# Six further slots for the weight stream in the middle of a trunk layer

## The chip, the cores and the metric

The kernel runs on all 8 cores of one Trainium2 chip. The cores don't talk to each other: each computes the output of its own 32 tokens of 256, and streams all weights from HBM for itself. The time is that of the slowest core, in microseconds (us) on the device.

## The reference, cut to what is computed

```python
h = layer_norm(x, ln_in_g, ln_in_b)                       # 256 tokens, width 2048
z = h @ w_in                                              # u_ssm | c_q | c_kv | k_r | g_attn | g_ssm
q = rms_norm(c_q, q_norm_g) @ w_uq                        # 16 heads, 128 + 64 rotated
kv = rms_norm(c_kv, kv_norm_g) @ w_ukv
attn = chunk_causal_attention(q, k, v)
y = gelu(s5_ssm(u_ssm, ...))                              # diagonal state space model
ssm = y * sigmoid(y @ w_glu)
merged = sigmoid(g_attn) * (attn @ w_proj_attn) + sigmoid(g_ssm) * (ssm @ w_proj_ssm)
h = layer_norm(ALPHA * h + merged @ w_out, ln_mix_g, ln_mix_b)
# PEER: 8 heads choose 16 of 16384 experts each, by product keys
s = einsum(h @ w_peer_q, sub_keys); expert, gate = top 16 of the sums of two top 16s
y = einsum(gate * gelu(einsum(h, peer_u[expert])), peer_v[expert])
out = layer_norm(ALPHA * h + y, ln_ffn_g, ln_ffn_b)
```

All of it is float32.

## The kernel before

**The stream.** All dense weights are cut into 123 units, numbered from 0 in the order of use. A unit is a tile of 128 partitions by 2048 numbers, 1 MB (`kr`, unit 51, is half of that). Their order is written out by hand in `PLAN`, which `schedule()` turns into `STEPS`; it is also the order in which TensorE works, with the small steps (folds, transposes, SSM steps, attention) in between. The stages that matter here, by units: the gates, `ssm` and `q_lat` come first; `kv` is units 39, 42, 46 and 49; `q_rope` 47 and 48; `q_nope` 50 and 52 to 54; `kr` 51; `q_abs` and `glu` 55 to 62; `proj_s` and `value` 63 to 74; `proj_a` 75 to 90; `out` 91 to 106; `peer` 107 to 122.

**The ring.** Units land in eight slots `ring0` to `ring7` of 8 KB in each partition. SyncE (SP) issues the transfers in order (L396, `kr` on L394). Unit u goes to slot u % 8, and before it is issued SP waits until unit u - 8 is used (`s_used`, counted by the last matmul of each unit). TensorE waits for a unit's landing (`s_land`), multiplies (L1094 for the projections, L1106 and L1116 for `ssm` and `kv`, L1126 for `kr`, L1088 for `value`) and counts it as used.

**The memory in question.** The SSM keeps `powers` (32 KB in each partition, from 96 KB on), `u` (8 KB from 128 on) and `bbT` (8 KB from 136 on). TensorE reads `powers` and `u` last in the eighth `carry` (L1196), which stands right behind unit 42, and `bbT` in the fourth `bu` (L1219), behind unit 47. The six tiles `extra0` to `extra5` lie over the same 48 KB: `extra0` to `extra3` over `powers`, `extra4` over `u`, `extra5` over `bbT`. Before, only the gathers use them.

**The end.** After the last `out` unit come a layer norm, its transposition (`h_T`), its repetition over the partitions (`h_rep`, a small transfer `gains` behind it), the `peer` units, and on VectorE the choice of experts (`choose`). When the first indices are there, GpSimd (POOL) issues 64 gathers of 1 MB each (L649), over fourteen slots: the six extras, then the ring in the order in which the last stream units leave it. VectorE multiplies the gathered rows of `peer_u` (L1023), TensorE those of `peer_v` (L1367). ScalarE (ACT) issues some transfers on a queue of its own: `keysT`, 1 MB, and small constants.

## Time and profile before

| | us |
|---|---|
| median of 3 timed runs (lowest, highest) | 636.66 (635.37, 636.93) |
| the profiled execution's own time | 632.52 |
| its span on the slowest core, core 3 | 630.6 |
| spans of the eight cores | 618.6 to 630.6 |

| engine, slowest core | busy us | share |
|---|---|---|
| TensorE, matmuls | 414.5 | 66% |
| VectorE | 221.7 | 35% |
| GpSimd | 207.4 | 33% |
| ScalarE | 80.4 | 13% |
| DMA | 200.89 MB, mean 319 GB/s | |

The profile is of one execution. Its windows give, for a stretch of the span, the busy time of each engine, TensorE's granted clock (1.0 is full speed) and what the core's 16 DMA engines did. The chain of waits follows the work that ended last back from the end: a DMA piece in it runs from the issue of a transfer to its landing, and the next piece is what waited for it.

### The profile page before, as it was taken

The numbers are of one execution on the slowest core, as the hardware profiler recorded it, in microseconds if no ns is written. First come the engines' busy times: TensorE is split into PE (matmuls) and PEld (weight loads), VectorE is DVE, ScalarE is ACT, GpSimd is POOL, SyncE is SP. The second block draws the span as 40 slices with busy tenths as digits, with TensorE's granted clock in tenths as the row PEclk, the third lists the DMA queues.
The fourth block names the chain that finished last, engine by engine and source line by source line (L and its number), as shares of the span: only waits on it lengthen the run. The fifth ranks groups of instructions, "written<-read, shape, count | busy, mean of one in ns | idle before, by whom it ended". The sixth has DMA issues, their size and how long they took to land.

```text
span 630.6 us, 5635 instructions; the slowest of 8 cores (618.6 to 630.6 us)
## 1 busy us (share of the span) xinstructions
PE 414.5 (66%) x2152; PEld 158.4 (25%) x2152; DVE 221.7 (35%) x564; ACT 80.4 (13%) x152; POOL 207.4 (33%) x240
## 2 busy tenths in 40 slices
PE   0899999999999797995765657664104404503664
PEld 0534443465554334360100002332000000000000
DVE  7920100145349902000000011568999172073002
ACT  3600201113010353110010002101100000000000
POOL 0399998300005610000000000032466484286210
PEclk9988888887789989796667557776555555555555
DMA  8999996999988999999999999999999999999992
GB/s 256 340 341 343 301 335 218 304 334 340 348 247 249 298 325 337 281 340 338 343 342 345 331 349 335 348 340 327 335 342 342 338 342 322 342 340 338 341 342 85
DMA packets 28172, 200.89 MB, mean 319 GB/s; under 512 B 3273, under 2 KB 3529, under 8 KB 3826
## 3 DMA queue, kind: packets, MB, share of 16 engines
q1 hardware_dynamic: 18576, 132.10, 63.2%
q0 software_dynamic: 9216, 67.11, 31.3%
q10 hardware_dynamic: 354, 1.32, 0.7%
q8 instruction: 17, 0.28, 0.2%
q14 instruction: 9, 0.07, 0.0%
HBM read 200.26 MB, written 0.26 MB: 318 GB/s over the span
## 4 chain that ended last, share of the span: by engine, by line
PE 35%; DMA 31%; DVE 13%; POOL 11%; issue 8%; SPq 1%; ACT 1%; DVEq 0%; POOLq 0%; ACTq 0%
DMA ring<-in_stream 26%; PE bank L1094 9%; PE bank L1106 9%; POOL ring L649 6%; DVE junk L1023 5%; POOL extra L649 4%; PE bank L1116 3%; DMA extra<-in_experts_v,idx 2%; DMA ring<-in_experts_v,idx 2%; PE bank L1196 2%; DVE z_own L827 2%; PE bank L1088 1%; PE bank L1181 1%; PE bank L1265 1%; PE bank L1281 1%
## 5 line engine op out<-in xcount | busy, mean ns | idle before, releaser
L649 POOL DMA_INDIRECT extra<-in_experts_u,idx x18 | 27.7, 1540 | 212.0 <-DVEq L1012 186.7
L1367 PE MATMUL bank<-ring,wd 128*32 128x512 f32 x160 | 38.5, 1055 | 48.3 <-DMA ring<-in_experts_v,idx 48.3
L1106 PE MATMUL bank<-ring,hT 128*128 128x512 f32 x128 | 67.4, 691 | 1.2 <-DMA ring<-in_stream 1.2
L1094 PE MATMUL bank<-ring,hT 128*32 128x512 f32 x416 | 64.5, 733 | 5.0 <-DMA ring<-in_stream 5.0
L1367 PE MATMUL bank<-extra,wd 128*32 128x512 f32 x96 | 23.2, 1060 | 64.1 <-DMA extra<-in_experts_v,idx 64.1
L1023 DVE SCALAR_TENSOR_TENSOR junk<-ring,h_rep 128x2048 f32<-128x2048 f32 x14 | 32.1, 2292 | 41.6 <-DMA ring<-in_experts_u,idx 40.5
L1023 DVE SCALAR_TENSOR_TENSOR junk<-extra,h_rep 128x2048 f32<-128x2048 f32 x18 | 41.2, 2291 | 8.3 <-DMA extra<-in_experts_u,idx 7.5
L649 POOL DMA_INDIRECT ring<-in_experts_v,idx x20 | 36.5, 1825 | 22.2 <-issue 20.4
L1094 PE MATMUL bank<-ring,mixT 128*32 128x512 f32 x128 | 28.8, 990 | 20.2 <-DMA ring<-in_stream 20.2
L1106 PEld LDWEIGHTS bank<-ring,hT 128*128 128x128 f32 x128 | 27.5, 219 | 37.7 <-issue 36.7
L1094 PE MATMUL bank<-ring,attT 128*32 128x512 f32 x128 | 24.9, 882 | 14.8 <-DMA ring<-in_stream 14.8
L1116 PE MATMUL bank<-ring,hT 128*128 128x512 f32 x64 | 34.2, 696 | 0.0
L630 POOL TENSOR_TENSOR xs<-z_own,turns 128x512 f32<-128x512 f32 x4 | 5.1, 1274 | 85.0 <-DVE z_own L827 85.0
L911 DVE TENSOR_SCALAR u<-bank,early 128x512 f32<-128x512 f32 x4 | 2.8, 746 | 85.2 <-PE bank L1106 85.2
L649 POOL DMA_INDIRECT ring<-in_experts_u,idx x14 | 16.0, 1145 | 30.8 <-issue 27.3
L649 POOL DMA_INDIRECT extra<-in_experts_v,idx x12 | 19.8, 1653 | 18.9 <-issue 16.5
L1367 PEld LDWEIGHTS bank<-ring,wd 128*32 128x32 f32 x160 | 4.1, 140 | 82.7 <-DMA ring<-in_experts_v,idx 55.2
L1367 PEld LDWEIGHTS bank<-extra,wd 128*32 128x32 f32 x96 | 2.5, 140 | 84.8 <-issue 31.6
L770 DVE TENSOR_TENSOR ssm_m<-bank,bb_rows 128x512 f32<-128x512 f32 x16 | 10.3, 686 | 35.9 <-PE bank L1196 35.8
L1094 PEld LDWEIGHTS bank<-ring,hT 128*32 128x32 f32 x416 | 13.2, 123 | 33.7 <-issue 25.8
L1196 PEld LDWEIGHTS bank<-u,powers 128*128 128x128 f32 x128 | 17.7, 223 | 4.3 <-issue 2.2
L1116 PEld LDWEIGHTS bank<-ring,hT 128*128 128x128 f32 x64 | 13.7, 220 | 18.2 <-issue 18.1
(286 smaller groups left out, 562.0 us busy)
## 6 DMA issues: line engine op xcount, KB each, us to landing
ring<-in_stream SPq DMA_DIRECT2D x122, 1024.0 KB, 18.2
x<-in_x SPq DMA_DIRECT2D x2, 1024.0 KB, 8.1
bc_in<-in_ssm_bc SPq DMA_DIRECT2D x1, 1024.0 KB, 15.0
keysT<-in_keysT ACTq DMA_DIRECT2D x1, 1024.0 KB, 11.2
ring<-in_kr SPq DMA_DIRECT2D x1, 512.0 KB, 3.9
ring<-in_experts_v,idx POOLq DMA_INDIRECT x20, 15.2
extra<-in_experts_u,idx POOLq DMA_INDIRECT x18, 14.9
out<-res SPq DMA_DIRECT2D x1, 256.0 KB, 2.0
```

The source lines that it names most:

```text
L649: pool.indirect_dma_start(out=slot(g)[:], out_offset=None, in_=a["experts_" + w], in_offset=at_).then_inc(s_gath[g % SLOTS], 16)
L770: last = dve.tensor_tensor(m[c], v, b, ALU.mult)
L827: last = dve.tensor_tensor_scan(z_own[:, s, ri, :], r, m0[:, k, ri, :], begin[:, ri, s:s + 1], ALU.mult, ALU.add)
L1023: dve.scalar_tensor_tensor(junk[:], slot(g)[:], 1.0, h_rep[:], ALU.mult, ALU.mult, accum_out=dot[:, b, i // 4, i % 4:i % 4 + 1]).then_inc( ...
L1088: last = pe.matmul(o[:, v], olT[:, p, TO * h:TO * (h + 1)], w[:, 512 * j + P * n:512 * j + P * (n + 1)], start=p == n == 0, stop=p == part ...
L1094: last = pe.matmul(o, source[stage](k), w[:, 512 * j:512 * (j + 1)], start=p == 0, stop=p == parts - 1)
L1106: last = pe.matmul(o[t][:], hT[:, 4 * p + j, t * P:(t + 1) * P], w[:, 512 * j:512 * (j + 1)], start=p == 0 and j == 0, stop=p == 3 and j == 3)
L1116: last = pe.matmul(kvb[t][:], hT[:, 4 * p + j, t * P:(t + 1) * P], w[:, 512 * j:512 * (j + 1)], start=p == 0 and j == 0, stop=p == 3 and j ...
L1181: last = pe.transpose(turn_bank(k)[:, n * P:(n + 1) * P], powers[:, 2 * k + n // 2, n % 2, :], ident)
L1196: last = pe.matmul(o[:, 64 * n:64 * (n + 1)].rearrange("p (a h) -> p a h", a=TT), powers[:, s, n % 2, :], u[:, :, 32 * s:32 * (s + 1)], st ...
L1265: pe.matmul(o, qaT[:, c, w], ckvT[:, c, :], start=c == 0, stop=False)
L1367: last = pe.matmul(acc[0][TO * c:TO * (c + 1), :], wd[b % 2][:, i, :], slot(g)[:, 512 * c:512 * (c + 1)], start=False, stop=n == PAIRS * P ...
```

## The change

The number of slots for the stream grows from 8 to 14 for part of the time. A table, `HOME`, is worked out when the kernel is built and gives each unit its slot; `UNIT_BEFORE` gives the unit that was in that slot before. From unit 51 (`MORE_FROM`) to unit 110 (the unit before `MORE_UNTIL`, the first of the second `peer` block) a unit goes to an unused extra tile, or, when there is none, to that of all fourteen slots whose unit is oldest. From unit 111 on only the eight ring slots are taken. The extras are entered by units 51 to 56.

A first use of `extra0` to `extra4` waits for all eight carries (`s_carry`), that of `extra5` for all four `bu` (`s_bu`); these waits stand in SP's queue in place of the wait for the unit eight before. Each slot has a landing semaphore of its own. The gathers take the extras first and then the ring slots in the order of their last units, 115 to 122; each of the first fourteen gathers now waits for its slot's last unit (107 to 110 for the first four, 97 and 98 for the next two). On TensorE, the first two small results wait for all of `hT`, and the first `q_nope` unit for `q_lat_T`.

```diff
+LAST_CARRY = next(n for n, s in enumerate(STEPS) if s == ("carry", SC - 1))
+MORE_FROM = sum(s[0] == "unit" for s in STEPS[:LAST_CARRY]) + RING
+MORE_UNTIL = UNIT[("peer", 1, 0)]
+
+def homes():
+    last, slots, before = [None] * SLOTS, [], []
+    for u in range(NUNIT):
+        fresh = [n for n in range(SLOTS) if last[n] is None and (n < RING or MORE_FROM <= u < MORE_UNTIL)]
+        used = sorted((last[n], n) for n in range(RING if not MORE_FROM <= u < MORE_UNTIL else SLOTS)
+                      if last[n] is not None)
+        n = fresh[0] if fresh else used[0][1]
+        slots.append(n)
+        before.append(last[n])
+        last[n] = u
+    order = sorted(range(RING, SLOTS)) + sorted(range(RING), key=lambda n: last[n])
+    return slots, before, order, last
+
+HOME, UNIT_BEFORE, GATHER_HOME, LAST_UNIT = homes()
+NTH_AT = [HOME[:u + 1].count(HOME[u]) for u in range(NUNIT)]
...
-        s_land = [sem(f"unit_landed{i}") for i in range(RING)]
+        s_land = [sem(f"unit_landed{i}") for i in range(SLOTS)]
...
+        slots = [*ring, *extra]
+        def unit_slot(u):
+            return slots[HOME[u]]
+        def landed(u):
+            return s_land[HOME[u]], 16 * NTH_AT[u]
         def slot(g):
-            n = g % SLOTS
-            return extra[n] if n < MORE else ring[(NUNIT + n - MORE) % RING]
+            return slots[GATHER_HOME[g % SLOTS]]
...
-                if u >= RING:
-                    sp.wait_ge(s_used, u - RING + 1)
+                if UNIT_BEFORE[u] is not None:
+                    sp.wait_ge(s_used, UNIT_BEFORE[u] + 1)
+                elif HOME[u] == SLOTS - 1:
+                    sp.wait_ge(s_bu, EIGHTS)
+                elif HOME[u] >= RING:
+                    sp.wait_ge(s_carry, SC)
...
-                    sp.dma_start(ring[u % RING][:], a["stream"][n]).then_inc(s_land[u % RING], 16)
+                    sp.dma_start(unit_slot(u)[:], a["stream"][n]).then_inc(s_land[HOME[u]], 16)
...
-                elif g >= MORE:
-                    pool.wait_ge(s_used, NUNIT - RING + (g - MORE) + 1)
+                else:
+                    pool.wait_ge(s_used, LAST_UNIT[GATHER_HOME[g]] + 1)
...
                 if USE[use] >= 2:
                     pe.wait_ge(*emptied(SMALL[USE[use] - 2]))
+                else:
+                    pe.wait_ge(s_hT, KC)
...
-            needs = {("q_rope", 0): emptied(("q_lat_T", 0)), ("glu", 0): (s_y, 1), ("proj_s", 0): (s_ssm, 1),
+            needs = {("q_rope", 0): emptied(("q_lat_T", 0)), ("q_nope", 0): emptied(("q_lat_T", 0)),
+                     ("glu", 0): (s_y, 1), ("proj_s", 0): (s_ssm, 1),
...
-                        pe.wait_ge(s_land[u_count % RING], 16 * (u_count // RING + 1))
+                        pe.wait_ge(*landed(u_count))
```

SP's queue around unit 51, before. The names are the slot, with its number first, and the source; the first row is unit 49, so the third is `kr`, unit 51.

```order
L396 DMA ring1_50<-in_stream 128x2048 [waits unit_used]
L396 DMA ring2_51<-in_stream 128x2048 [waits unit_used]
L394 DMA ring3_52<-in_kr 128x1024 [waits unit_used]
L396 DMA ring4_53<-in_stream 128x2048 [waits unit_used]
L396 DMA ring5_54<-in_stream 128x2048 [waits unit_used]
L396 DMA ring6_55<-in_stream 128x2048 [waits unit_used]
L396 DMA ring7_56<-in_stream 128x2048 [waits unit_used]
L396 DMA ring0_49<-in_stream 128x2048 [waits unit_used]
L396 DMA ring1_50<-in_stream 128x2048 [waits unit_used]
```

The same nine units, 49 to 57, with the change.

```order
L432 DMA ring1_50<-in_stream 128x2048 [waits unit_used]
L432 DMA ring2_51<-in_stream 128x2048 [waits unit_used]
L430 DMA extra0_72<-in_kr 128x1024 [waits carry_made]
L432 DMA extra1_73<-in_stream 128x2048 [waits carry_made]
L432 DMA extra2_74<-in_stream 128x2048 [waits carry_made]
L432 DMA extra3_75<-in_stream 128x2048 [waits carry_made]
L432 DMA extra4_76<-in_stream 128x2048 [waits carry_made]
L432 DMA extra5_77<-in_stream 128x2048 [waits bu_made]
L432 DMA ring3_52<-in_stream 128x2048 [waits unit_used]
```

The order of the units is the same; units 51 to 56 moved from ring slots to the extras, their waits from the used count to `s_carry` and `s_bu`, and unit 57 goes to `ring3`, which unit 43 leaves.

POOL's queue at the start of the gathers, before:

```order
L649 DMA extra0_72<-in_experts_u,idx_160 128x2048 [waits indices_ready]
L649 DMA extra1_73<-in_experts_u,idx_160 128x2048
L649 DMA extra2_74<-in_experts_u,idx_160 128x2048
L649 DMA extra3_75<-in_experts_u,idx_160 128x2048
L649 DMA extra4_76<-in_experts_u,idx_160 128x2048
L649 DMA extra5_77<-in_experts_u,idx_160 128x2048
L649 DMA ring3_52<-in_experts_u,idx_160 128x2048 [waits unit_used]
L649 DMA ring4_53<-in_experts_u,idx_160 128x2048 [waits unit_used]
```

And with the change:

```order
L685 DMA extra0_72<-in_experts_u,idx_160 128x2048 [waits unit_used,indices_ready]
L685 DMA extra1_73<-in_experts_u,idx_160 128x2048 [waits unit_used]
L685 DMA extra2_74<-in_experts_u,idx_160 128x2048 [waits unit_used]
L685 DMA extra3_75<-in_experts_u,idx_160 128x2048 [waits unit_used]
L685 DMA extra4_76<-in_experts_u,idx_160 128x2048 [waits unit_used]
L685 DMA extra5_77<-in_experts_u,idx_160 128x2048 [waits unit_used]
L685 DMA ring7_56<-in_experts_u,idx_160 128x2048 [waits unit_used]
L685 DMA ring0_49<-in_experts_u,idx_160 128x2048 [waits unit_used]
```

The extras now have a wait for their last stream units, and the ring slots are entered at `ring7`, which unit 115 leaves, where before it was `ring3`, left by the same unit.

## Rows read from the trace of the kernel before

**Rows 1.** The page: span, and DMA in 40 equal slices (tenths busy; GB/s).

```profile
span 630.6 us, 5635 instructions; the slowest of 8 cores (618.6 to 630.6 us)
...
DMA  8999996999988999999999999999999999999992
GB/s 256 340 341 343 301 335 218 304 334 340 348 247 249 298 325 337 281 340 338 343 342 345 331 349 335 348 340 327 335 342 342 338 342 322 342 340 338 341 342 85
```

**Rows 2.** Windows: stretch; PE, PEld, DVE, ACT, POOL busy; clock, DMA share, GB/s.

```profile
140.00:170.00 30.00, 30.00 (x147) 17.29 (x146) 12.44 (x24) 5.16 (x11) 0.00 (x0) 0.78 1.00 340
...
180.00:297.50 117.50, 100.06 (x781) 48.70 (x780) 44.12 (x135) 28.32 (x51) 21.17 (x22) 0.90 0.95 305
297.50:373.50 76.00, 47.27 (x200) 6.46 (x200) 1.38 (x2) 3.07 (x4) 0.00 (x0) 0.59 1.00 341
373.50:430.00 56.50, 34.82 (x202) 14.70 (x202) 27.66 (x126) 9.48 (x22) 6.74 (x7) 0.71 0.99 340
430.00:617.00 187.00, 65.86 (x280) 10.85 (x280) 91.33 (x148) 5.27 (x13) 93.34 (x57) 0.51 0.99 338
```

**Rows 3.** The chain of waits, 270 to 393 us: start, duration, what.

```profile
270.62 7.53 PE bank L1088 x125
...
279.36 18.14 DMA ring<-in_stream
297.54 1.98 PE bank L1094 x8
299.53 22.72 DMA ring<-in_stream
...
373.53 1.98 PE bank L1094 x8
...
384.37 5.68 DMA gains<-in_ln_ffn
...
392.13 1.87 PE bank L1094 x8
```

**Rows 4.** SP's waits, 160 to 280 us: in total, times, longest.

```profile
SPq L396 <- PE bank L1116: 39.9, 4, 12.6
```

**Rows 5.** SP's issue of unit 50, its landing after issue, issue of unit 51.

```profile
179.96 0.33 SPq L396 DMA_DIRECT2D ring<-in_stream  x1
...
DMA to landing us min/median/max: 5.4/5.4/5.4
...
183.25 0.33 SPq L394 DMA_DIRECT2D ring<-in_kr  x1
```

**Rows 6.** Timeline of TensorE: the eighth carry and the fourth `bu`.

```profile
179.75 2.25 PE L1196 MATMUL bank<-u,powers 128*128 128x64 f32 x16
...
196.82 1.16 PE L1219 MATMUL bank<-u_blk,bbT 128*128 128x128 f32 x8
```

**Rows 7.** SP's issues of units 56, 57, 62, 71 and 76.

```profile
199.04 0.33 SPq L396 DMA_DIRECT2D ring<-in_stream  x1
...
206.07 0.33 SPq L396 DMA_DIRECT2D ring<-in_stream  x1
...
222.70 0.33 SPq L396 DMA_DIRECT2D ring<-in_stream  x1
...
255.71 0.33 SPq L396 DMA_DIRECT2D ring<-in_stream  x1
...
267.77 0.33 SPq L396 DMA_DIRECT2D ring<-in_stream  x1
```

**Rows 8.** The transfer of keysT: duration of its issue in ns, start.

```profile
L541 ACTq DMA_DIRECT2D keysT<-in_keysT x1: 348/348/348, 222.4 to 222.4; - x1
```

**Rows 9.** Timeline of POOL: the first gather.

```profile
410.70 1.12 POOL L649 DMA_INDIRECT extra<-in_experts_u,idx  x1 [186.70 <-DVEq L1012]
```

**Rows 10.** Windows of core 0, with the columns of rows 2.

```profile
core 0 of [0, 1, 2, 3, 4, 5, 6, 7], span 629.6 us
...
180.00:297.50 117.50, 99.89 (x784) 48.01 (x783) 44.14 (x135) 28.16 (x51) 21.21 (x22) 0.90 0.91 305
```

More of the change, by code:

```diff
@@ L393, in _ @@
                 elif stage == "kr":
-                    sp.dma_start(ring[u % RING][:, 0:KC * ROPE], a["kr"]).then_inc(s_land[u % RING], 16)
+                    sp.dma_start(unit_slot(u)[:, 0:KC * ROPE], a["kr"]).then_inc(s_land[HOME[u]], 16)
                 else:
-                    sp.dma_start(ring[u % RING][:], a["stream"][n]).then_inc(s_land[u % RING], 16)
+                    sp.dma_start(unit_slot(u)[:], a["stream"][n]).then_inc(s_land[HOME[u]], 16)
                     n += 1
@@ L1073, in _ @@
                     stage, b, p = rest
-                    w = ring[u_count % RING]
+                    w = unit_slot(u_count)
                     if stage in ROWS:
@@ L1102, in _ @@
                             pe.wait_ge(s_turned, SC)
-                        pe.wait_ge(s_land[u_count % RING], 16 * (u_count // RING + 1))
+                        pe.wait_ge(*landed(u_count))
                         for t in range(TT):
@@ L1112, in _ @@
                             pe.wait_ge(s_cread, 4)
-                        pe.wait_ge(s_land[u_count % RING], 16 * (u_count // RING + 1))
+                        pe.wait_ge(*landed(u_count))
                         for t in range(TT):
@@ L1121, in _ @@
                         o = next_small((stage, b, p))
-                        pe.wait_ge(s_land[u_count % RING], 16 * (u_count // RING + 1))
+                        pe.wait_ge(*landed(u_count))
                         for k in range(KC):
```

## The prediction

> **What bounds the kernel now.** I read the slices of the page first [rows 1]. Each slice is 15.8 us. The DMA digit is 9 nearly everywhere, and from the eighteenth slice to the last but one the DMA moves 322 to 349 GB/s. TensorE is busy for 47 of the 76 us between 297.5 and 373.5 [rows 2]. So the second half is bound by bytes. The dents are what a better stream could win: slices 12 and 13 (247 and 249 GB/s), 14 and 15 (298, 325) and 17 (281). The windows say the same in stages [rows 2]: 340 GB/s in 140 to 170 us, 305 between 180 and 297.5, then 341, 340 and 338 to the end of the gathers. The chain of waits [rows 3] shows where TensorE stops being the limit: from 279.4 us on its pieces are transfers of the stream (18.14 us, then 22.72 and two of some 23.5 us), with a 2 us piece of TensorE between two of them. The stream's order gives names to these landings: 373.53 is the last `out` unit, 106, and since each piece spans the eight slots of the ring, the ones before are units 98, 90 and 82 (landed 297.5).
>
> Why does the DMA dent? SP's queue waits [rows 4]: the stream's issues wait for matmuls, 39.9 us in four waits on line 1116 alone (the `kv` units). A slot is refilled only when TensorE has used it, and TensorE, held by those units and by the attention's serial steps, gets through the units up to 279 us slowly. Unit 50 is issued at 179.96 and lands 5.4 us later, at 185.4; `kr`, unit 51, is issued at 183.25 [rows 5]. With an empty queue a transfer takes 5.4 us from issue to landing; in the queue it takes 3.1 us of the line. So the loss is both the wait and the restart after it.
>
> The Trainium skill, page "DMA: Bandwidth & Descriptors", section "Anatomy of one DMA", puts about 2 us of fixed cost on a transfer beside its bytes, some 4.4 us for 1 MB alone. The trace has 5.4 us alone and 3.1 us queued, so it agrees that the fixed part hides behind a queue that isn't empty and not otherwise.
>
> **The change, part by part.** Nothing is removed or added in bytes or matmuls; what moves is when SP may issue.
>
> 1. Units 51 to 55 (`kr`, three of `q_nope`, the first `q_abs`) go to fresh slots as soon as the eighth carry is done. Its last matmuls end at 179.75 + 2.25 = 182.0 [rows 6]. Before, unit 51 was issued at 183.25 and the later ones one by one behind TensorE, unit 56 at 199.04 [rows 5, 7]. Now five are queued at about 182.1 to 183.5, 4.5 MB-units or 14 us of transfers, behind unit 50 which is unchanged and lands at 185.4. They cover until 185.4 + 4.5 x 3.12 = 199.4.
>
> 2. Unit 56 goes to the slot over bbT and waits for the fourth `bu`, 196.82 + 1.16 = 198.0 [rows 6]. SP's queue is in order, so units 57 and later stand behind this wait. An empty queue needs about 1.9 us before bytes flow again (5.4 us less about 3.1, less rounding), so bytes of 56 flow at 199.9, against 199.4 when unit 55 is done. The price is 0 to 1 us; I take 0.5.
>
> 3. From unit 57 on a slot is the one used 14 units ago (12 to 14 by the table). When 56 is out, at 198.3, units 43 to 48 have been used or are being used (199.0), so six more issues follow within a microsecond. I followed the rest with the use times of before: unit 63 needs unit 49, used at 206.1, when 57 lands and 58 to 62 are queued; unit 68 needs unit 54, used at 222.7, when 63 to 67 are still queued, 15 us; unit 77 needs unit 63, used at 255.7, while 72 to 76 are still to land, 15 us; unit 82 needs unit 68, used at 267.8, with 76 to 81 to land (the times are those at which SP issued eight slots further on before [rows 7]). The queue doesn't run empty in any of them.
>
> So between the landing of unit 50 and that of unit 82 the DMA works without a gap on 31 units of 1 MB, half a unit of `kr`, and keysT, 1 MB, which is issued at 222.4 by ScalarE and takes its share [rows 8]: 32.5 units. Per unit: (373.53 - 297.54) / 24 = 3.17 us from the chain [rows 3], or 1.049 MB / 341 GB/s = 3.08 us from the windows [rows 2]; I take 3.12. That is 32.5 x 3.12 = 101.4 us, and 0.5 us for the restart: unit 82 lands at 287.3 instead of 297.5, **10.2 us earlier**. With 3.17 and a full microsecond for the restart it is 8.5 us, with 3.08 and none 12.0. A second way: 180 to 297.5 carries 305 GB/s x 117.5 us = 35.8 MB, which at 341 take 105.1 us, so 12.4 us are lost there, and 2.0 of them (the empty line until 50 is issued and flows) stay: 10.4.
>
> Does TensorE follow? Up to unit 76 it isn't limited by landings: the last of the serial work ends with `value` and its fold, 270.62 + 7.53 and on to 279.3 [rows 3], and its inputs only land earlier. So it reaches unit 75 at 279.4 as before, and finds units 75 to 79 landed (75 at 287.3 - 7 x 3.12 = 265.5). A unit costs it at most the 1.98 us of the chain's row, against 3.12 for the DMA: 279.4 + 1.98k meets 265.5 + 3.12k at k = 12, so the backlog is gone by about 304 us. From there on it waits for the stream as before, and unit 106 lands 10.2 us earlier.
>
> The ring must not stop the stream meanwhile: unit 89 would flow at about 306 and needs unit 75 used, about 282. There are 24 us to spare, so even a serial part that ran some microseconds later would cost nothing at the end.
>
> 4. Behind unit 106 come norm, h_T, h_rep, the `peer` units, the selection, and the gathers. The chain from 373.53 to the first gather at 410.70 [rows 9] is 37 us, and in it the line has 16 `peer` units of 1 MB, 50 us. It stays full with the eight slots of before (340 GB/s in 373.5 to 430). The change gives this stage four units more in the queue and no more bytes, so its length stays. The gathers are at 338 GB/s for 187 us [rows 2]; they have the same 14 slots in an equivalent order of release, and all of them shift by 10.2 us. The new wait of the first six gathers is for units up to 110, used before unit 111, whose matmuls start at 392.13 [rows 3]; the first index came at 410. It costs nothing.
>
> 5. New waits on TensorE (the first two small results wait for all of hT, `q_nope` for qlT): both were done long before, or stood under an earlier wait in the same queue. Nothing.
>
> **Other cores.** Core 0, with 629.6 us as near the end as any, moves 305 GB/s in the same stretch, as core 3 does [rows 2, 10], so it gains alike; the shortest core is at 618.6 [rows 1] and doesn't set the end.
>
> **Sum.** I round the 10.2 to 10.0, since the ends lean a little down. The slowest core's 630.6 becomes 620.6 in its trace, the profiled run's 632.5 becomes 622.5. The three timed runs have a median of 636.7, 4.1 above the profiled one; the same step from there gives **626.7 us**.
>
> **Rivals.**
>
> A. *The supply is shared, and the idle time was lent.* If a neighbouring core moved faster while this one had its dents, then filling all dents at once slows all. With 3.26 us for a unit in the 32.5 units the stage takes 106 us and the gain falls to about 5.5 us: 631 us. Against it: core 0 and core 3 have their dents in the same stretch [rows 2, 10], and the stages without dents lie together at 338 to 341 GB/s. The Trainium skill, page "HBM Reference", section "Specifications (TRN2)", says that two cores share a domain, about 358 GB/s each with both streaming and about 425 for one alone. No window here shows the 425, which would appear if a partner's pause were being used. Chance 0.10.
>
> B. *The gain is given back.* The released time would be lost again if TensorE, not the stream, set the end of `out`. It has 32 units from 75 to 106; at 1.98 us each, 279.4 + 63.4 = 342.8, and the stream ends at 363.3. It would take 2.9 us a unit to lose everything, which nothing here shows. Or the slots do not do what they say: if the fourth `bu` came 10 us late, SP would stand and unit 56 with all behind it. Nothing that the change touches delays `bu`. Time 634.8 to 638. Chance 0.05.
>
> C. *Slower: a deep queue slows transfers.* From about 285 to 363 us SP is now 13 units ahead instead of 7. Should a unit cost 3.65 us there instead of 3.12, 24 units cost 12.7 us, more than the gain of 10: 639 us. The point from which this is a loss is 3.54 us. For it speaks only that this trace never has 13 in the queue. Against it: at the start some eleven transfers are out at once, and slices 2 to 4 move 340 to 343 GB/s [rows 1]; and the small gains transfer behind eight queued units took 5.68 us [rows 3], so a backlog doesn't hold up other queues. Chance 0.03.
>
> **How the numbers follow.** The forecast has 0.82, A 0.10, B 0.05, C 0.03. The forecast's own range is 636.7 - 12 to 636.7 - 8.5, and 1.2 us each way for the run's own spread (635.4 to 636.9): 623.5 to 629.4. To hold 8 in 10 I extend it over A, to 632.5. Measurements of this kernel can tell 0.3%, 1.9 us, from nothing: faster by more holds the forecast and A, 0.92; within it most of B, 0.05; slower C, 0.03.
>
> **What would show it.** Right: 180 to 280 us at about 335 GB/s or more without a dent below 300; unit 82's landing near 287; the first gather near 400.5; TensorE's part to 279 unchanged; 341 GB/s after that. The step on the restart is wrong if the line is empty for over 1 us near 199. Rival A shows as a full DMA share with under 325 GB/s from 200 to 280, B as idle DMA between 280 and 365 or a first gather at 410, C as a full share below 300 GB/s from 290 to 360. What would make the prediction wrong most easily is a smaller gain through slower transfers, not a stall.

## The result, and the profile after

| | before | with the change |
|---|---|---|
| median of 12 timed runs, us (lowest, highest) | 637.04 (635.37, 640.58) | 633.08 (630.69, 635.31) |
| the profiled execution's own time | 632.52 | 632.53 |
| its span on the slowest core | 630.6, core 3 | 630.6, core 1 |

The ratio is 0.9934, with a 95% interval of 0.9911 to 0.9957: 4.0 us faster. (Ratios, here and below, leave out executions in which one half of the cores ran slower at a lower clock, so they can differ a little from the quotient of the medians.) The forecast was 10.0 us less, 626.7 us, and its range ended at 632.5: the direction held and the size did not. The two profiled executions end at the same time. Their medians don't, so one of them is not typical of its kernel, and the experiments had to say which.

First the windows of core 3 with the change, with the stretches and columns of [rows 2].

```profile
core 3 of [0, 1, 2, 3, 4, 5, 6, 7], span 627.0 us
...
180.00:297.50 117.50, 103.54 (x802) 50.77 (x800) 44.12 (x135) 28.75 (x52) 21.19 (x22) 0.93 0.96 320
297.50:373.50 76.00, 45.00 (x199) 6.11 (x198) 4.01 (x9) 2.68 (x4) 0.00 (x0) 0.57 1.00 341
373.50:430.00 56.50, 36.40 (x204) 14.78 (x204) 29.83 (x141) 10.30 (x24) 7.33 (x8) 0.68 1.00 330
430.00:617.00 187.00, 65.78 (x278) 10.12 (x278) 86.44 (x127) 4.36 (x10) 92.64 (x57) 0.50 0.98 336
```

The long stretch moves 320 GB/s where it moved 305; 341 was the aim. Cut finer, the same columns, core 3 of the kernel before and then the changed one:

```profile
180.00:200.00 20.00, 20.00 (x110) 10.84 (x110) 17.34 (x67) 2.75 (x4) 4.15 (x4) 0.93 0.82 245
200.00:220.00 20.00, 15.73 (x155) 6.73 (x157) 19.35 (x52) 6.05 (x11) 13.18 (x14) 0.95 0.97 287
220.00:250.00 30.00, 27.51 (x227) 14.55 (x218) 5.33 (x15) 13.06 (x24) 3.85 (x5) 0.92 0.99 330
250.00:270.00 20.00, 17.30 (x76) 5.91 (x80) 1.40 (x2) 4.41 (x10) 0.00 (x0) 0.83 0.94 292
```

```profile
180.00:200.00 20.00, 20.00 (x100) 10.54 (x98) 13.19 (x53) 2.16 (x3) 2.12 (x2) 0.92 0.80 272
200.00:220.00 20.00, 18.29 (x104) 7.41 (x96) 19.45 (x61) 6.11 (x12) 11.35 (x12) 1.00 0.96 297
220.00:250.00 30.00, 25.68 (x280) 13.97 (x281) 8.01 (x18) 13.42 (x24) 7.72 (x10) 0.94 1.00 340
250.00:270.00 20.00, 15.81 (x76) 5.76 (x74) 2.78 (x4) 4.08 (x9) 0.00 (x0) 0.83 1.00 345
270.00:297.50 27.50, 23.76 (x256) 13.10 (x252) 0.69 (x1) 2.98 (x5) 0.00 (x0) 0.94 1.00 332
```

The dents of 220 to 270 us are filled: 340 and 345 GB/s for 330 and 292. What is left lies between 180 and 220: 272 and 297 GB/s, for 245 and 287 before. The queue of SP there, and TensorE's carry and fourth `bu` [rows 5, 6]:

```profile
184.14 0.33 SPq L432 DMA_DIRECT2D ring<-in_stream  x1
186.21 0.33 SPq L430 DMA_DIRECT2D extra<-in_kr  x1
186.58 15.35 SPq L432 DMA_DIRECT2D extra<-in_stream  x5
201.98 10.04 SPq L432 DMA_DIRECT2D ring<-in_stream  x8
```

```profile
183.93 2.25 PE L1235 MATMUL bank<-u,powers 128*128 128x64 f32 x16
...
200.41 1.16 PE L1258 MATMUL bank<-u_blk,bbT 128*128 128x128 f32 x8
```

Unit 50 is issued at 184.14, not 179.96: this execution is 4.2 us late before the changed part begins. The carry ends at 186.2 and `kr` and four more units go out within 2.2 us, as step 1 has it (the row of five holds units 52 to 56). The fourth `bu` ends at 201.57 and unit 56 goes behind it, as step 2 has it; the first of the eight rows after it is unit 57. The chain of waits [rows 3]:

```profile
270.26 23.07 DMA extra<-in_stream
293.37 1.06 PE bank L1133 x8
294.44 3.66 PE bank L1344 x4
298.09 2.78 PE bank L1133 x9
300.87 33.10 DMA extra<-in_stream
333.97 33.88 DMA ring<-in_stream
367.89 1.98 PE bank L1133 x8
...
378.73 5.34 DMA gains<-in_ln_ffn
```

A transfer of the stream waits 33 us in the queue instead of 23: SP is ahead by more. Unit 82 lands at 293.3 (before 297.5), unit 106 at 367.9 (before 373.5). The first gather, 404.28 for 410.70 [rows 9]:

```profile
404.28 1.12 POOL L685 DMA_INDIRECT extra<-in_experts_u,idx  x1 [176.08 <-DVEq L1048]
```

So on core 3 the first gather comes 6.4 us earlier, from a start 4.2 us later, yet the core ends only 3.6 earlier, at 627.0. To compare executions that start the stage at different times, the table cuts each trace at the same five events. It holds the means over the eight cores, in us, worked out from each core's issues and landings. A landing is the last of the semaphore's steps for that transfer, and the gathers are counted from the first issue to the last landing.

| kernel's trace | unit 50 issued | unit 50 to 82, landings | 82 to 106 | 106 to first gather | gathers | unit 50 issued to end |
|---|---|---|---|---|---|---|
| before | 177.0 | 111.4 | 75.1 | 37.0 | 210.8 | 449.1 |
| with the change | 180.2 | 104.4 | 75.1 | 37.4 | 213.5 | 445.9 |

Three readings. The stage that the change is for became 7.0 us shorter, not 10.2. The gathers, which nothing touches, look 2.7 us longer. And this execution reached unit 50 3.2 us later, by code that is the same in both but for a wait of the first small results. That is no effect of the change: three later traces of the changed kernel issue unit 50 at 174.2 to 178.3.

### The profile page after: what moved, and what is told of

It is laid out like the page before. It is cut to its first block, busy times and chain, and to the rows that moved or that the text cites. A ratio compares the mean times of both kernels' runs of the same rounds, so it can differ in the third digit from the quotient of the medians.

```text
span 630.6 us, 5638 instructions; the slowest of 8 cores (620.7 to 630.6 us)
## 1 busy us (share of the span) xinstructions
PE 415.6 (66%) x2152; PEld 161.8 (26%) x2152; DVE 221.6 (35%) x564; ACT 80.4 (13%) x152; POOL 204.8 (32%) x240
## 4 chain that ended last, share of the span: by engine, by line
PE 34%; DMA 32%; DVE 13%; POOL 10%; issue 9%; SPq 1%; ACT 1%; DVEq 0%; POOLq 0%; ACTq 0%
DMA ring<-in_stream 18%; PE bank L1145 9%; PE bank L1133 9%; DMA extra<-in_stream 9%; POOL ring L685 6%; DVE junk L1059 5%; POOL extra L685 4%; PE bank L1155 3%; PE bank L1235 3%; DMA extra<-in_experts_v,idx 2%; DMA ring<-in_experts_v,idx 2%; DVE z_own L863 2%; PE bank L1220 1%; PE bank L1304 1%; PE bank L1344 1%
## 5 line engine op out<-in xcount | busy, mean ns | idle before, releaser
L1133 PE MATMUL bank<-ring,hT 128*32 128x512 f32 x384 | 60.4, 742 | 8.7 <-DMA ring<-in_stream 8.7
L685 POOL DMA_INDIRECT ring<-in_experts_v,idx x20 | 35.0, 1748 | 23.3 <-issue 21.1
L1145 PEld LDWEIGHTS bank<-ring,hT 128*128 128x128 f32 x128 | 27.6, 219 | 37.7 <-issue 36.6
L1133 PE MATMUL bank<-ring,mixT 128*32 128x512 f32 x80 | 19.1, 1060 | 11.3 <-DMA ring<-in_stream 10.6
L1235 PEld LDWEIGHTS bank<-u,powers 128*128 128x128 f32 x128 | 21.1, 260 | 4.3 <-issue 2.2
L1235 PE MATMUL bank<-u,powers 128*128 128x64 f32 x128 | 21.5, 346 | 0.0
L1133 PE MATMUL bank<-ring,attT 128*32 128x512 f32 x80 | 14.3, 822 | 7.4 <-DMA ring<-in_stream 7.4
```

What stands on the lines that cost most here:

```text
L685: pool.indirect_dma_start(out=slot(g)[:], out_offset=None, in_=a["experts_" + w], in_offset=at_).then_inc(s_gath[g % SLOTS], 16)
L1133: last = pe.matmul(o, source[stage](k), w[:, 512 * j:512 * (j + 1)], start=p == 0, stop=p == parts - 1)
L1145: last = pe.matmul(o[t][:], hT[:, 4 * p + j, t * P:(t + 1) * P], w[:, 512 * j:512 * (j + 1)], start=p == 0 and j == 0, stop=p == 3 and j == 3)
L1235: last = pe.matmul(o[:, 64 * n:64 * (n + 1)].rearrange("p (a h) -> p a h", a=TT), powers[:, s, n % 2, :], u[:, :, 32 * s:32 * (s + 1)], st ...
```

## Experiments

The theory after this result: the mechanism is as predicted, but a unit costs 3.2 us in the stage instead of 3.12, since the pair of cores shares the supply; the rest of the missing 6 us is the scatter of executions. Rivals: the gathers really became slower (by the new order of slots); the wait for `bu`, in order in SP's queue, costs the rest; the slots after unit 75 harm the later stages.

**Both kernels once more, as they are.** No edit.

> The kernel before, once more, for a second trace of it on the chip that also runs the others. Theory P (a pair of cores shares the supply of HBM, and a core's gap was partly used by its partner): the summed rate of cores 0 and 1 in 200 to 280 us lies at 650 to 665 GB/s although each core alone shows about 325, and single 5 us windows above 370 GB/s on one core stand beside gaps of its partner; the ratio is 1.00. Theory Q (the trace of before on record was a favourable one): the issue of unit 50 lies 2 to 5 us later than the 180.0 us on record, and the gather stage moves 332 to 335 GB/s like the changed kernel's and not 338. Rival R (the gathers of the changed kernel are slower by the change itself): the gather stage moves 338 here and 333 in the changed kernel on the same chip.

> The changed kernel once more, beside the kernel before. Ratio 0.9934 again within 0.002. From issue of unit 50 to the end: 445 to 447 us on the mean of the cores, against 449 before; landing of unit 50 to landing of unit 82: 104 us against 111. If theory Q holds, the stage from the last `out` landing to the last gather is equally long in both traces (within 1 us of 250); if R holds, it is 3 us longer here.

The kernel before against itself: 637.67 beside 638.97 us, 0.9975 (0.9940 to 1.0009). The changed kernel: 629.65 beside the same 638.97, 0.9853 (0.9788 to 0.9919), a gain of 9.3 us, more than the 3 to 5.5 that a repeat of the first ratio would have given. Two further repeats stood beside the later experiments:

> The changed kernel a third time, beside the next three on one chip. The two measurements so far gave 0.9934 (0.9911 to 0.9957) and 0.9853 (0.9788 to 0.9919). Theory N (the size is that of the traces, issue of unit 50 to the end 446 us against 449 to 453 before, so 3 to 7 us, and the rest is TensorE's granted clock ahead of unit 50, which differs from run to run and sets when the stage begins): ratio 0.989 to 0.994. Theory of the prediction (10 us): ratio 0.982 to 0.987.

> The changed kernel a fourth time. So far its gain was 4.0, 9.3 and 6.7 us at the median. Theory N2 (each core gains about 7 us in its stage, and the slowest core more where TensorE's granted clock stays below 0.85 up to 280 us in a core with eight slots, since these cores alone lose 3 to 9 us more with eight): ratio between 0.986 and 0.993, and the profiled cores end 444 to 447 us behind their issue of unit 50 again. Against it: a ratio over 0.995 or a mean above 449.

630.10 us beside 636.82 us, 0.9870 (0.9823 to 0.9917), again more than was expected, and 629.1 beside 636.74, 0.9899 (0.9859 to 0.9939). The gains at the median are 4.0, 9.3, 6.7 and 7.6 us, 6.9 on average. The forecast's 0.984 lies within the second and third intervals and outside the first and fourth, so the timing alone would not refute it. The stage of the traces does. Here they are, cut as above:

| trace | unit 50 issued | 50 to 82 | 82 to 106 | 106 to first gather | gathers | unit 50 issued to end |
|---|---|---|---|---|---|---|
| before, again | 176.6 | 112.9 | 75.8 | 36.6 | 212.7 | 453.1 |
| changed, again | 174.2 | 104.5 | 75.4 | 36.8 | 213.7 | 445.8 |
| changed, third | 178.3 | 104.5 | 75.4 | 36.6 | 213.7 | 445.7 |
| changed, fourth | 174.3 | 103.7 | 75.4 | 36.2 | 213.6 | 444.3 |

The changed kernel is steady: 103.7 to 104.5 in the stage, 444.3 to 445.9 from unit 50 to the end. The kernel before isn't. Its second trace needs 453.1 us where its first, the one that the prediction was read from, needed 449.1. Its gathers took 212.7 us, so the 210.8 was a favourable value. From the first gather to the end it takes 220.2 and 222.1 us, and 223.2 and 223.4 in two of its variants below (with a stall, and on two cores), with the old order of slots in all; the changed kernel takes 222.9 to 223.2. So the "slower gathers" fall. The expected sign in the kernel before, a unit 50 that comes 2 to 5 us later, did not show (176.6 for 177.0), nor did the sum of 650 to 665 GB/s on cores 0 and 1 from 200 to 280 us (327 + 310). Why the stage varies in the kernel before is seen on core 7 of its second trace, which needs 121.1 us from unit 50 to 82, beside core 6 of the changed kernel, which needs 107.0. The windows, columns as in [rows 2], the kernel before first:

```profile
240.00:260.00 20.00, 15.81 (x59) 9.48 (x62) 4.59 (x7) 4.68 (x12) 0.00 (x0) 0.74 0.83 283
260.00:280.00 20.00, 20.00 (x116) 8.59 (x110) 0.00 (x0) 2.99 (x5) 0.00 (x0) 0.78 0.88 274
```

The changed kernel, core 6 of its second trace:

```profile
240.00:260.00 20.00, 15.81 (x63) 9.94 (x65) 4.58 (x7) 5.16 (x12) 0.00 (x0) 0.75 1.00 347
260.00:280.00 20.00, 20.00 (x112) 8.11 (x105) 0.00 (x0) 2.99 (x5) 0.00 (x0) 0.77 1.00 338
```

On both cores TensorE's granted clock is 0.74 to 0.78 from 240 to 280 us, a mean of stretches at 0.81 and at 0.50 (the lower level, 1.2 GHz); TensorE was busy for at least 15.81 of each 20 us. With eight slots the stream stops for it (DMA share 0.83 and 0.88); with fourteen it doesn't (1.00). All cores of the two traces say the same. With eight slots, cores 6 and 7 have a mean clock of 0.79 and 0.76 from 240 to 280 us and need 118.1 and 121.1 us from unit 50 to 82, the other six, at 0.86 to 0.96, 108.0 to 112.4. With fourteen, cores 6 and 7 are at 0.76 and need 107.0 and 105.2, the others 102.3 to 106.6. So the slots are worth most on a core whose TensorE is slow there, and how slow the slowest core is differs from one execution to the next. What lowered the clock there was not tested.

**Is the wait for `bu` a cost?** The slot over bbT is entered ten units later, when the `bu` are long done, so that no wait stands in SP's queue.

```diff
-        fresh = [n for n in range(SLOTS) if last[n] is None and (n < RING or MORE_FROM <= u < MORE_UNTIL)]
+        fresh = [n for n in range(SLOTS) if last[n] is None
+                 and (n < RING or MORE_FROM + 10 * (n == SLOTS - 1) <= u < MORE_UNTIL)]
```

> The changed kernel, but the slot over bbT is entered by unit 61 in place of unit 56, so that SP doesn't stand at the wait for the fourth bu (units 56 to 60 go to ring slots left by then). In the trace of the changed kernel the landings of units 55 and 56 lie 2.8 to 5.5 us apart instead of 3.1, and cores 0 and 6 drop to 167 and 203 GB/s for 5 us there. If that bubble costs at the end (theory B), this is 1 to 2 us faster than the changed kernel: ratio to before 0.990 to 0.992. If the partner core uses the bubble (theory P), it is within 0.7 us of the changed kernel.

> The variant with the sixth slot entered by unit 61, once more. The first time it was 0.9 us faster than the changed kernel beside it, less than the scatter. If the bubble at unit 56 costs, 1 to 2 us faster than the changed kernel here; if the bytes missed there are made up, within 0.7 us.

628.71 us, 0.9842 (0.9816 to 0.9869), where the changed kernel on the same chip had 629.65; and 630.87, 0.9890 (0.9852 to 0.9929), where it had 630.10. Once 0.9 faster and once 0.8 slower: no difference that the timing can tell. The stage took 104.3 and 103.6 us, against 104.4, 104.5, 104.5 and 103.7. Unit 56 then lands 3.1 to 3.2 us behind unit 55; in the changed kernel it took 4.2, 3.3, 3.7 and 3.2 in the mean of the cores, and 5.5 and 5.6 on cores 0 and 2 of the first trace. So the gap at the wait is there in some executions, about 1 us in the mean as step 2 had it, and is made up later.

**Are all slots needed, and all the time?** The extras only until `proj_a` begins (unit 75), and four extras instead of six.

```diff
-MORE_UNTIL = UNIT[("peer", 1, 0)]
+MORE_UNTIL = UNIT[("proj_a", 0, 0)]
```

> The changed kernel with the six slots given back at unit 75, the first proj_a, so that the stream is at most eight units ahead from about 285 us on, as before. If the deep queue after 285 us costs something later (rival C of the prediction, or slower gathers by it), this is faster than the changed kernel by 2 us or more: ratio under 0.990. If the depth after the stage does nothing, the ratio is that of the changed kernel, 0.992 to 0.995, and landing of 82 to landing of 106 is 74 to 76 us in both.

631.78 us, 0.9898 (0.9828 to 0.9967), between the kernel before and the changed one and separable only from the former. The profiled execution was a long one, 638.35 us. Its stage took 107.9 us in the mean, but not alike on all cores: 102.8 to 104.5 on cores 0, 1, 4 and 5, 108.7 on core 3 and 112.7 to 113.6 on cores 2, 6 and 7. The granted clock from unit 50's landing to 280 us divides them alike: 0.93 to 0.96 on the first four, 0.80 to 0.85 on the others. The window of core 2, columns as in [rows 2] (its low clock lies ahead of it):

```profile
260.00:280.00 20.00, 20.00 (x200) 12.24 (x196) 0.69 (x1) 3.29 (x6) 0.00 (x0) 1.00 0.78 248
```

There unit 78 had landed at 273.3 us when TensorE's progress let unit 79 out at 274.5, into an empty queue; on core 0 unit 79 went out at 273.0 with 78 still to land, at 277.4. The depth behind unit 75 is used, then, on a core with a low clock, and the rival by which it does harm falls: the kernel is not faster without it, and 82 to 106 takes 75.8 us here and 75.1 to 75.4 with fourteen slots.

```diff
-        fresh = [n for n in range(SLOTS) if last[n] is None and (n < RING or MORE_FROM <= u < MORE_UNTIL)]
-        used = sorted((last[n], n) for n in range(RING if not MORE_FROM <= u < MORE_UNTIL else SLOTS)
+        fresh = [n for n in range(RING + 4) if last[n] is None and (n < RING or MORE_FROM <= u < MORE_UNTIL)]
+        used = sorted((last[n], n) for n in range(RING if not MORE_FROM <= u < MORE_UNTIL else RING + 4)
...
-                else:
+                elif LAST_UNIT[GATHER_HOME[g]] is not None:
                     pool.wait_ge(s_used, LAST_UNIT[GATHER_HOME[g]] + 1)
```

> The changed kernel with four further slots for the stream in place of six (the four over powers; no wait on the fourth bu). By the walk of the prediction with twelve slots, unit 75 needs unit 63, used at 255.7, with 71 to 74 still to land: the line stays full, so four slots should give what six give within 1.5 us. If the gain grows with depth, 2 to 4 us less gain than six.

628.93 us, 0.9879 (0.9822 to 0.9937), beside 630.10 of the changed kernel; the stage took 104.7 us. The four slots over `powers` give what six give; `u` and bbT add nothing that can be measured. One core of the eight, core 7, needs 109.3; its clock from 240 to 280 us is 0.79, and with fourteen slots cores at 0.76 need 105.2 and 107.0, so the last two slots may be worth something on such a core. That rests on one core.

**Is the ring's slack real?** Step 3 claims over 20 us of it. Ten extra calls of a matmul (20 rows in the trace), whose result nobody reads, stand ahead of the last `out_lat` in both kernels.

```diff
                     c = rest[0]
+                    if c == 3:
+                        for _ in range(10):
+                            pe.matmul(bub[0][:], ident, hT[:, 0:2, :], start=True, stop=True)
```

> The kernel before with ten more matmuls of 128x128x512 on TensorE ahead of the last out_lat (they write a bank that nobody reads then): some 8 to 9 us of extra serial work in the attention stage. With eight slots the stream waits for it: ratio to before 1.010 to 1.016 (6 to 10 us slower). If the serial stage had slack, it would be under 1.003.

> The changed kernel with the same ten matmuls. By the prediction's step the ring has 24 us to spare, so the stream doesn't notice: the stretch from the landing of unit 50 to that of unit 106 is 179 to 181 us as without them, and the time is that of the changed kernel on the same chip, within 1.5 us (ratio to before 0.983 to 0.990). If TensorE is near the bound there (rival B), it is 3 to 9 us slower than the changed kernel.

The timeline of TensorE shows the stall, 8.85 us, alike in both; this is the kernel before.

```profile
265.87 8.85 PE L1280 MATMUL bank<-hT,early 128*128 128x512 f32 x20
```

Timed: 643.48 us, 1.0106 (0.9998 to 1.0215), and 632.18, 0.9937 (0.9873 to 1.0001), both beside 637.81. Both intervals reach 1.000, and 632.18 is more than was expected (627 to 631.4, and within 1.5 us of the changed kernel, which was not timed beside it). So the timing shows neither the cost of the stall nor its absence, and the argument rests on the traces. Without the extra slots, unit 50 to 82 grows from 111.4 and 112.9 to 115.4, by 2.5 to 4 us of the 8.85; with them it stays, at 103.8, and from unit 50 to the end it takes 444.7 us (444.3 to 445.9 without the stall). The first window is the kernel before with the stall, core 3, the second the changed one with it.

```profile
260.00:280.00 20.00, 20.00 (x96) 9.55 (x95) 0.00 (x0) 2.39 (x4) 0.00 (x0) 1.00 0.83 285
```

```profile
260.00:280.00 20.00, 20.00 (x165) 12.28 (x165) 0.00 (x0) 1.19 (x2) 0.00 (x0) 1.00 1.00 335
```

In these traces a stall of nearly 9 us on TensorE costs the stream nothing with fourteen slots. That is the slack of step 3, shown by itself.

**Is the supply shared?** Both kernels on core 0 alone, and the kernel before on cores 0 and 1 alone.

```diff
...
-    r = run_bass_kernel_spmd(nc, maps, core_ids=list(range(CORES)))
+    r = run_bass_kernel_spmd(nc, maps[:1], core_ids=[0])
...
```

These versions leave out the other cores' tokens and repeat the rows of the cores that run (two in the pair), so their output is not the layer's.

> The kernel before on core 0 alone; the other seven do nothing, and the output repeats this core's rows for all. Theory P (two cores share a supply of about 680 GB/s; a core alone moves more): the gather stage moves over 400 GB/s, against 338 with eight cores, and a unit costs 2.5 to 2.6 us of the line. In the stage from 180 to 280 us the DMA then has far more idle time. Rival (each core's own DMA engines are the limit at 341 GB/s): 338 to 345 GB/s in the gathers here too.

> The changed kernel on core 0 alone, its rows repeated as the output. If a unit costs 2.5 us, fourteen slots hold 35 us and the ring stops the stream again: landing of unit 50 to landing of unit 82 then shrinks less than the bytes allow, but against the kernel before on one core it still gains 8 to 14 us at the end. If the engines are the limit, the gain is the 8 to 10 us of the eight-core case with no difference in the gathers.

> The kernel before on cores 0 and 1 alone (their rows are repeated for the others). If the supply of 680 GB/s belongs to a pair of cores, the gathers move 335 to 342 GB/s on each of the two as with eight cores, against 408 on one core alone. If it is that of a die or of the chip, they move over 400 on each here.

539.78 and 527.87 us for one core, one execution each: 11.9 us faster. 636.52 us for the pair, also one execution, where all eight cores had 636.74. The windows of core 0, columns as in [rows 2], the kernel before alone and then in a pair:

```profile
core 0 of [0], span 538.0 us
...
40.00:140.00 100.00, 97.69 (x523) 48.24 (x525) 19.01 (x33) 18.71 (x34) 69.31 (x115) 1.00 0.92 369
...
400.00:500.00 100.00, 32.56 (x156) 4.44 (x160) 71.83 (x84) 2.12 (x5) 70.24 (x41) 0.55 1.00 408
```

```profile
core 0 of [0, 1], span 631.5 us
...
40.00:140.00 100.00, 100.00 (x425) 44.79 (x423) 9.35 (x14) 13.85 (x23) 71.21 (x118) 0.81 0.95 316
...
400.00:500.00 100.00, 39.61 (x200) 13.19 (x200) 71.81 (x205) 6.46 (x20) 35.49 (x29) 0.56 0.99 336
```

In the gathers a core alone moves 408 GB/s at a full DMA share, and 336 beside its neighbour. Units 82 to 106 take 60.0 us alone, 2.50 a unit, and 74.8 in the pair, 3.12. With fourteen slots the core alone needs 94.6 us from unit 50 to 82, where 32.5 x 2.50 = 81.3 would be the bytes alone: there the ring still stops the stream. So 338 GB/s is the core's half of a shared supply, and what one core of a pair leaves, the other can have. The same is seen for 5 us at a time in the changed kernel, cores 0 and then 1:

```profile
185.00:190.00 5.00, 5.00 (x17) 2.74 (x17) 4.79 (x23) 0.00 (x0) 0.00 (x0) 0.88 1.01 422
195.00:200.00 5.00, 5.00 (x27) 2.47 (x24) 4.90 (x20) 0.60 (x1) 2.19 (x3) 1.00 0.60 167
```

```profile
185.00:190.00 5.00, 5.00 (x42) 3.03 (x44) 2.20 (x4) 0.00 (x0) 0.00 (x0) 0.87 0.67 195
195.00:200.00 5.00, 5.00 (x15) 2.37 (x14) 4.90 (x21) 0.00 (x0) 0.65 (x1) 1.00 0.94 360
```

Each core's time counts from its own first instruction; the traces have no common clock. That the windows fit together all the same is seen over all traces with both cores of a pair: 86 windows of 5 us between 30 and 550 us move over 370 GB/s, and the neighbour moves 206 on average in the same window, 276 in the one before it and 315 in the one behind it. So while core 1 has not yet been released by its carry and moves 195 GB/s, core 0 moves 422, its five queued units are used up early, and it stands at the wait for `bu` with 167. The Trainium skill, page "HBM Reference", section "Specifications (TRN2)", has about 358 GB/s for each of two cores that stream and about 425 for one that streams alone. The gathers have 336 in the pair and 408 alone: the same in kind, a little below.

**Can the slots come sooner?** Each pair of carries is the last reader of a part of `powers`, so four of the extras can be entered after the second, fourth, sixth and eighth carry.

```diff
+CARRIES = [2, 4, 6, 8, 8]
+def entered(carries):
+    step = next(n for n, s in enumerate(STEPS) if s == ("carry", carries - 1))
+    return sum(s[0] == "unit" for s in STEPS[:step]) + RING
+FIRST = [0] * RING + [entered(c) for c in CARRIES] + [MORE_FROM + 10]
...
-        fresh = [n for n in range(SLOTS) if last[n] is None and (n < RING or MORE_FROM <= u < MORE_UNTIL)]
-        used = sorted((last[n], n) for n in range(RING if not MORE_FROM <= u < MORE_UNTIL else SLOTS)
+        fresh = [n for n in range(SLOTS) if last[n] is None and FIRST[n] <= u < MORE_UNTIL]
+        used = sorted((last[n], n) for n in range(RING if u >= MORE_UNTIL else SLOTS)
...
-                    sp.wait_ge(s_carry, SC)
+                    sp.wait_ge(s_carry, CARRIES[HOME[u] - RING])
```

> The six slots entered as soon as their own part of the tables is read: those over powers by units 39, 44, 48 and 51 after the second, fourth, sixth and eighth carry, that over u by unit 52, that over bbT by unit 61. The changed kernel still has 6 to 7 us between the landings of units 49 and 50, because SP waits for unit 42; here the line has three units more by then. If that gap is lost time (as the pair's sums say, 480 to 630 GB/s of 680 in 180 to 200 us), this is 3 to 6 us faster than the changed kernel on the same chip. If the time is regained later or the gap is covered by the partner, within 1 us.

> The version whose slots are entered carry by carry, once more, beside the changed kernel: 1.5 to 4 us faster than that (it was 2.4 at the median the first time), with 2 to 4 us between the landings of units 49 and 50. If the gap at unit 50 isn't worth anything, the two are within 1 us.

627.73 us, 0.9850 (0.9811 to 0.9889), where the changed kernel beside it had 630.10; then 630.26, 0.9875 (0.9836 to 0.9914), where that had 629.1. In the traces unit 50 lands 2.5 and 2.6 us behind unit 49 instead of 4.4 to 5.2, so that restart is gone, which 3 to 6 us were expected of; from the last carry to the end it is 442.2 and 440.6 us against 442.6 to 444.0. That is some 2 us in the mean of the traces, which the timing could not separate from the changed kernel. Against the changed kernel it is once 2.4 us faster and once 1.2 slower, and the 1.5 to 4 us expected of the repeat did not come. Both times it is faster than the kernel before.

## Why the prediction was right in direction and wrong in size

**Step 1, five units at once behind the carry: right.** The five go out as said. Unit 50 took 6.0 us from issue to landing in the mean of the cores, against 5.4 in the first trace before and 5.8 in the second, so the 5.4 of [rows 5] was at the low end; whether the units behind it slow it as well can't be told from these. (The 4.4 us that the prediction sets beside it is an estimate from the Trainium skill, page "DMA: Bandwidth & Descriptors", section "Anatomy of one DMA", whose figures are for transfers that GpSimd issues; unit 50 is issued by SP, and 5.4 to 6.0 is what holds here.) Units 51 to 55, though, did not come at the forecast price; see step 3.

**Step 2, the wait for `bu`: right in size, wrong in its reason.** The cover was worked out as 4.5 units at 3.12 us. A unit doesn't cost 3.12 us while the partner pauses, and core 0 had used its cover up earlier. The gap is 1.1 us in the mean of the first trace (4.2 less 3.1), and taking it away changed nothing.

**Step 3, the sum: here it failed.** "32.5 x 3.12 = 101.4 us, and 0.5 us for the restart" gave 101.9 us from unit 50 to 82. Core 3 took 103.2, the mean core 104.4, 104.5, 104.5 and 103.7: 2.4 us more, 3.2 us a unit. The failed term is the price of 3.12, and most of the miss lies in the first units, where no stretch of the trace before had been priced. The means over the eight cores of the four traces of the changed kernel, in us for 1 MB:

| units, landings | first | again | third | fourth | forecast |
|---|---|---|---|---|---|
| 51 to 55 (4.5 MB) | 3.37 | 3.52 | 3.42 | 3.40 | 3.12 |
| 56 | 4.17 | 3.27 | 3.65 | 3.22 | 3.62 |
| 57 | 3.38 | 3.46 | 3.43 | 3.36 | 3.12 |
| 58 to 82 and keysT (26 MB) | 3.14 | 3.15 | 3.15 | 3.15 | 3.12 |

The first seven units cost 1.1 to 1.9 us more than forecast, the other 26 MB 0.6 to 0.8. From unit 57 on the aim was thus nearly met: 336 to 338 GB/s, as between units 82 and 106.

Why the first units are dearer stays open. It isn't the wait for `bu`: with the slot entered later, units 51 to 55 cost 3.52 and 3.37. There the DMA share is 1.00 at 315 GB/s in the first of the two traces, which is the sign of rival A, for some 15 us. Nor does the pair as a whole look short of supply, where it was added up: in the first trace with the change core 3 moves 272 and 297 GB/s in the windows of 20 us from 180 to 220 us, and core 2 beside it 315 and 334, in sum 587 and 631, under the 676 of two full halves. (The first of these windows also holds the empty line ahead of unit 50, which lands at 190.1, and this line is not part of the 32.5 units.) And the core alone, without a neighbour, pays 2.87 for units 51 to 55 where it later pays 2.50, in one execution. So it hasn't been shown that loans between neighbours that ended are the cause.

The loans themselves are real (the short windows under "Is the supply shared?"), and the argument against rival A was wrong: "No window here shows the 425". The windows of 5 us that I had read were of core 3 alone. Cores 1 and then 0 of the same trace of the kernel before:

```profile
225.00:230.00 5.00, 5.00 (x44) 1.95 (x44) 0.00 (x0) 2.67 (x5) 0.00 (x0) 1.00 1.06 423
225.00:230.00 5.00, 4.88 (x44) 2.22 (x44) 0.00 (x0) 3.86 (x7) 0.15 (x1) 1.00 0.95 283
```

The second part of the miss is what the gain was counted from. The 10.2 us were worked out on core 3, which needed 112.1 us from unit 50 to 82; the mean core needed 111.4. So of 10.2 us, 0.8 were never there on the mean core, and 2.4 went to the price: 7.0 remain. A core alone gains 107.4 - 94.6 = 12.8 us in the stage and 11.9 in the time; with a unit at 2.50 it had more idle time to fill, so that says nothing on the loans.

The other parts of step 3 held. TensorE's last serial work ends at 282.4 against 279.9 on core 3, with a start 4.2 us later, so it was not slowed. TensorE waits for the stream again from 290 us on, earlier than the 304 worked out. The slack of the ring is shown by the traces with the stall.

**Step 4, the later stages: right.** 82 to 106 takes 75.1 to 75.4 us as before (75.1 and 75.8), 106 to the first gather 36.2 to 37.4 (37.0, 36.6, and 36.1 for the pair). The gathers take 213.5 to 213.7 against 210.8, 212.7 and, for the pair, 213.9; only the trace that the prediction used is short by 2 us or more against all of these but its own repeat. **Step 5, new waits on TensorE:** no trace shows one.

**The sum over the whole kernel.** For the two first traces the 449.1 - 445.9 = 3.2 us are made of 7.0 from the stage, less 0.6 for the landing of unit 50, 0.4 ahead of the gathers, 2.7 in the gathers, and roundings. Against the kernel before's second trace it is 453.1 - 445.8 = 7.3 us. The short gathers don't touch the forecast, which is a difference in one stage, but they do touch this comparison: two traces give 3.2 or 7.3 us depending on which one of the kernel before is taken. The forecast's last step, "the same step from there", assumed that the stage's gain on one core is the gain of the slowest core at the median. An execution's length also goes together with TensorE's mean granted clock: over the cores of the timed runs, the span falls by about 3.1 us for each 0.01 of it (correlation -0.76 for the changed kernel and -0.84 for the one before). Which of the two drives the other was not tested. With spans that lie up to 10 us and more apart between cores, it may decide the slowest of eight as much as the stage does.

**Rivals.** A's premise holds, since the supply is shared and idle time is lent, but its price doesn't: it had 106 us at 3.26 a unit, and from 220 us on core 3 shows no full share under 325 GB/s. B is out: no idle DMA between 297 and 373 us (share 1.00), and the first gather came 6.4 us earlier. C is out as far as the depth went: when unit 106 is issued, 11 units before it are still to land on core 3 (7 in the kernel before), not the 13 of the prediction, and 82 to 106 is unchanged.

What is settled: the change is worth 7 to 9 us in the stage (103.7 to 104.5 us against 111.4 and 112.9), and between 4.0 and 9.3 us at the median in four comparisons. What decides the value within that span is open; the part of it that the kernel before contributes, by stalls on a core with a slow clock, is seen in the cores of one pair of traces and in the version that gives the slots back at unit 75.

## What to carry to other kernels

A deeper ring pays where the consumer is sometimes slower than the stream, and its worth is largest on the unluckiest core; check with a stall written into both kernels whether the slack is real. When you cost the filling of dents, don't take the rate of the undisturbed stretch for the first transfers behind a restart: here they cost 3.4 us for 1 MB, and 3.15 from the eighth on. If a neighbour shares the supply, look at 5 us windows of both cores of the pair, since what one leaves the other may already be using. And before you work out a sum from one trace, cut two traces of the same kernel at the same events: here the parts of the kernel before, and the whole from unit 50 on, differ by 1.5 to 4 us between two executions, which is the size of the effect.

## What the runs showed of the hardware that was not expected

- The pair of cores sets the speed, not the eight. One core alone needs 539.78 us, two neighbours 636.52 (one execution each), all eight 637; in the gathers 408, 336 and 338 GB/s.
- TensorE's granted clock is lower beside a running neighbour. From 40 to 140 us it is 1.00 (2.4 GHz) for the core alone, with either kernel, and 0.81 on both cores of the pair, with TensorE busy for 97 us or more of the 100 in all of them, and unit 50 is issued at 151.0 us against 179.7 and 184.2; the slower stream has a part in that. In the whole span it is 0.801 alone, 0.694 and 0.695 in the pair.
- A transfer of 1 MB takes 2.50 us of the queue for a core alone and 3.12 beside its neighbour.
